# One 1 MB buffer from TensorE's gather slots to VectorE's ring

## The diff under test

VectorE's ring for tile 0 has 7 buffers in place of 6, TensorE has 2 slots in place of 3. The buffer at `arena[6 * D]` changes its owner; the two slots left are `arena[7 * D]` and `gB`. Since `gB` is now slot 1, its first use (by turn 1 rather than turn 2) waits for `xn_ready`. All waits that are counted by `UT0` and `UP` follow; the memory used is the same.

```diff
-UT0, UT1, UT2, UP = 6, 7, 6, 3
+UT0, UT1, UT2, UP = 7, 7, 6, 2
...
-        UX = ring(UT0 * D, 2) + [gB[:, :]]
+        UX = ring(UT0 * D, 1) + [gB[:, :]]
...
-                    elif i == 2:
+                    elif i == UP - 1:
                         pool.wait_ge(s["xn_ready"], 4 * L + 4)
```

## The computation

```python
q = (xn @ w_query).reshape(b, s, PEER_HEADS, 2, PEER_DKEY // 2)
sc = jnp.einsum('bshpc,hpnc->bshpn', q, sub_keys)
s_top, i_top = lax.top_k(sc, K)             # K = 16, 8 heads
...
expert = jnp.take_along_axis(cand_idx, pos, axis=-1)
gate = jax.nn.softmax(best, axis=-1)
...
act = jax.nn.gelu(jnp.einsum('tkd,td->tk', u[e], xt))   # 128 rows of 2048 for each token
return jnp.einsum('tk,tkd->td', g * act, v[e])
```

## Where the time went without the edit

| what | value |
|---|---|
| median of 3 runs | 3008.47 us (3005.03 to 3009.71) |
| profiled execution | 3007.43 us, span 3005.6 us |
| PE / DVE / POOL busy over the span | 77% / 71% / 36% |
| moved by DMA | 1058.78 MB, mean 352 GB/s |
| tile 0 of layer 0 | about 538 to 897 us of the span |
| tile 0 of layer 1 | about 1784 to 2156 us of the span |

### Profiler output for the unedited kernel

One profiled execution on the slowest core, in us unless ns is written; L12 is line 12 of the kernel. 1 busy time (PEld: TensorE's weight loads), 2 busy tenths in 40 slices (PEclk: granted clock), 3 DMA queues, 4 the chain that ended last, 5 costly groups with the idle time before them and its releaser, 6 DMA issues.

```text
span 3005.6 us, 26389 instructions
## 1 busy us (share of the span) xinstructions
PE 2319.2 (77%) x9174; PEld 1707.0 (57%) x9174; DVE 2130.7 (71%) x3110; ACT 824.9 (27%) x2109; POOL 1081.7 (36%) x1028
## 2 busy tenths in 40 slices
PE   8999999778873332799999888788443419999996
PEld 4686545677862332566665557778432316666654
DVE  1242122799999989856666768989998997566667
ACT  1242120112228986100000021212298941000000
POOL 0000000523334333444456624323333334444665
PEclk8999999889985555899999998999755559999998
DMA  5333235899999999899999969999999998999999
GB/s 215 140 112 140 112 116 234 344 413 412 390 389 420 421 416 421 301 410 409 409 409 409 409 265 417 408 411 378 388 421 416 417 420 293 410 409 409 409 409 360
DMA packets 196883, 1058.78 MB, mean 352 GB/s; under 512 B 23952, under 2 KB 24592, under 8 KB 123664
## 3 DMA queue, kind: packets, MB, share of 16 engines
q0 software_dynamic: 147456, 805.37, 66.1%
q1 hardware_dynamic: 49296, 251.74, 21.2%
HBM read 1054.53 MB, written 2.10 MB: 352 GB/s over the span
## 4 chain that ended last, share of the span: by engine, by line
DMA 45%; PE 27%; DVE 20%; issue 3%; POOL 3%; ACT 2%; DVEq 0%; SPq 0%; ACTq 0%; POOLq 0%
DMA arena<-pvg,idx_all 20%; DMA arena<-pu,ints 14%; DVE arena L1311 10%; DMA xnT<-pvg,idx_all 7%; PE bank L1496 7%; DMA arena<-pu,idx_all 4%; PE bank L1581 3%; DVE h L1351 3%; PE bank L1784 3%; PE bank L1733 2%; PE low L1698 2%; PE bank L1791 1%; PE bank L1837 1%; PE low L1687 1%; POOL xnT L543 1%
## 5 line engine op out<-in xcount | busy, mean ns | idle before, releaser
L1311 DVE CUSTOM_DVE_ANT_0 arena<-arena,low 128x2048 f32<-128x2048 f32 x418 | 944.5, 2285 | 93.0 <-DMA arena<-pu,ints 39.9
L1858 PE MATMUL low<-arena 128*128 128x512 f32 x2048 | 901.7, 600 | 31.2 <-DMA arena<-pvd 30.6
L1858 PEld LDWEIGHTS low<-arena 128*128 128x128 f32 x2048 | 601.6, 296 | 331.1 <-DMA arena<-pvd 68.5
L527 POOL DMA_INDIRECT arena<-pu,idx_all x200 | 222.7, 1113 | 862.5 <-DVE idx_all L1280 567.1
L1351 DVE SCALAR_TENSOR_TENSOR h<-arena,cst,h 128x1024 f32<-128x1024 f32 x248 | 318.0, 1285 | 163.8 <-DMA arena<-pvg,idx_all 163.1
L1351 DVE SCALAR_TENSOR_TENSOR h<-xnT,cst,h 128x1024 f32<-128x1024 f32 x248 | 317.6, 1285 | 163.5 <-DMA xnT<-pvg,idx_all 162.3
L1837 PE MATMUL bank<-arena 128*128 128x128 f32 x768 | 194.9, 434 | 294.5 <-ACT arena L846 294.5
L543 POOL DMA_INDIRECT arena<-pvg,idx_all x256 | 280.6, 1096 | 242.9 <-DVE h L1351 177.6
L543 POOL DMA_INDIRECT xnT<-pvg,idx_all x256 | 280.5, 1096 | 238.6 <-DVE h L1351 178.0
L1837 PEld LDWEIGHTS bank<-arena 128*128 128x128 f32 x768 | 167.8, 322 | 322.4 <-ACT arena L846 321.4
L569 ACT ACTIVATE h<-low 128x512 f32<-128x512 f32 x8 | 4.3, 589 | 938.6 <-PE low L1858 938.6
(11 more groups left out here) (256 smaller groups left out, 2182.6 us busy)
## 6 DMA issues: line engine op xcount, KB each, us to landing
arena<-pvd SPq DMA_DIRECT2D x256, 512.0 KB, 6.8
arena<-w_proj SPq DMA_DIRECT2D x22, 2048.0 KB, 7.8
arena<-wq SPq DMA_DIRECT2D x16, 2048.0 KB, 11.9
arena<-w_out SPq DMA_DIRECT2D x9, 2048.0 KB, 7.7
gB<-gains SPq DMA_DIRECT2D x4, 1024.0 KB, 10.1
arena<-pu,ints POOLq DMA_INDIRECT x256, 12.3
xnT<-pvg,idx_all POOLq DMA_INDIRECT x256, 13.8
arena<-pvg,idx_all POOLq DMA_INDIRECT x256, 13.9
```

Source lines behind the costliest of these rows:

```text
L527: nc.gpsimd.indirect_dma_start(U[t][slot], None, pu[L], bass.IndirectOffsetOnAxis(idx_p[:, d:d + 1] if t else row(n), 0)).then_inc(u_got[t ...
L1311: vec.tensor_tensor_reduce(out=u, in0=u, in1=low[:, :] if staged else xns[0], scale=1.0, scalar=0.0, op0=ALU.mult, op1=ALU.add, accum_out= ...
L1858: ins = mm(psum[2 * t + c][:, 0:VH], W[t][:, :, n], vdense[:, n % DR, c * VH:(c + 1) * VH], start=False, stop=n == NK - 1)
```

## Timing with the edit

Change in run time: +4.4%.

The changed kernel takes 3138.73 us (3136.64 to 3140.57, 4 runs) against 3009.01 us of the kernel before (3005.03 to 3009.71, 4 runs): a ratio of 1.0436, 95% interval 1.042 to 1.0453, 129.7 us slower. The profiled execution has a span of 3138.7 us against 3005.6 us.

The account below looks back on a forecast made before the run. Tile 0 was taken as nearly full on DMA (0.99 busy), VectorE (43.69 us) and TensorE (40.97 us of a head's 45); five projections a layer at some 4 us, 40 us over two layers, gave 3045 us, range 3010 to 3080.

Parts of the forecast that it names:

- the direction: Whole kernel: slower by over 0.2%, given chance 0.83; within 0.2% had 0.09.
- order does the harm: Tile 0: bytes stay the same; the loss comes from GpSimd blocking one turn, four rows, earlier, about 757 to 774 us.
- the seventh buffer would not help: Tile 0, VectorE's ring: the added buffer does not help, since its gathers stand behind the blocked one.
- part of the delay is a shift of phase that is paid once: Tile 0: VectorE reaches its row up to 17 us late, but part of that is paid only once.
- 3 to 5 us a head for five heads: Tile 0: each further head loses this as DMA engines run dry and TensorE waits; five projections a layer.
- some 36 us forecast: Whole kernel: the predicted loss, from five projections a layer at some 4 us, 40 us over two layers; 3045 us predicted.
- the blocked gather of the prediction: Tile 0: GpSimd's gather for TensorE's slot blocks from about 757 to 774 us, holding VectorE's rows behind it.
- The rival that I had named: Tile 0: transfers cover the block, seventh buffer cuts waits; some 3 us in each of four stretches, 2996 us; chance 0.08 (faster).
- the block that the prediction foresaw: Tile 0: GpSimd waiting for TensorE's slot across a query projection, from about 757 to 774 us.

## Looking back

### Why the prediction was wrong in size

**The main cause.** The move of one buffer slowed the kernel by 129.7 us because two slots close a ring of waits that three slots leave open. The link that the prediction did not have is the "picks": the products of four TensorE turns lie in one PSUM bank, and VectorE reduces them after three dots of the next head. The ring runs so: TensorE's query projection delays the transposes that free a slot; GpSimd's gather for that slot blocks VectorE's rows behind it in the queue (17.94 us); VectorE's dot comes late (11.56 us), and so do the picks that it does after two more dots; TensorE's next turn, which needs the PSUM bank that the picks free, waits 14.71 us after its first four transposes; and so the next projection is late. One turn of the ring takes 58 us a head, where the kernel before has 46.8 us between projections ((795.22 - 607.85) / 4). Cut by doing the picks ahead of the head's first dot, with two slots still, the kernel took 3025.72 us; cut by issuing VectorE's rows ahead of TensorE's, 3023.71 us; against 3006.49 us of the kernel before timed beside them, that leaves 19.2 and 17.2 of the 130 us.

**Right: the direction, and that order does the harm.** The prediction said that GpSimd would block one turn earlier, for some 17 us in place of 10.70 us, and that the row of VectorE behind it would arrive late. The trace shows 17.94 us and a dot that waits 11.56 us; the row took 7.85 us to arrive, where the prediction had some 11.8 us.

The Trainium skill says in "DMA: Bandwidth & Descriptors", section "Anatomy of one DMA — SWDGE (gpsimd) path", that DMA engines do not wait on semaphores and that a wait is spent on the issuing sequencer before dispatch. This trace agrees: through the 17.94 us no gather behind the blocked one left, while the DMA engines, 0.96 busy from 726 to 744 us, worked off what had been issued before.

**Right: the seventh buffer would not help.** With the slot taken away and VectorE left at 6 buffers, the kernel took 3134.59 us, against 3138.73 us with 7.

**Wrong: "part of the delay is a shift of phase that is paid once".** This is the step that failed. I took VectorE's late row as a delay that the pipeline mostly absorbs after one head, since I followed the path from TensorE to VectorE and not the one back. The picks are the way back: TensorE's next group of four turns cannot get past its first transposes before VectorE has reduced the last group, and VectorE does that after the late row. This wait, 14.1 to 16.0 us, is paid in six heads of each layer. The row for it was in the trace before: TensorE waited 36.3 us for the picks in tile 0 of layer 0, 13.55 us and 14.70 us of it at once.

**Wrong in size: 3 to 5 us a head for five heads.** Between projections it was 11.3 us a head (58.1 against 46.8 us), and the heads after the last projection lost time as well, since the wait for the picks goes on there: from the start of the fifth projection to the end of the tile it is 123.6 us in place of 101.4 us. Without the ring the estimate is nearer: with early picks in both kernels, the moved buffer costs 24.3 us in all (some 36 us forecast) and 2.6 us between projections (47.0 against 44.4 us). There GpSimd still waits 127.4 us for TensorE's two slots in tile 0 of layer 0 (98.4 + 29.0 us), against 12.2 us with three, and the DMA engines are 0.96 busy over the tile. That fits the blocked gather of the prediction, but no run shows that it is all of the 24.3 us.

**The rival that I had named**, transfers in flight covering the blocked time, was half right. They covered the block that the prediction foresaw (0.96 busy from 726 to 744 us, helped by a 2 MB load of query weights issued at 736.82 us). They did not cover the second block of each head, 18.29 us behind the wait for the picks, which the prediction did not have: the DMA engines were 0.07 busy from 766.6 to 772 us. From one projection to the next, stretches of 58 us moved 288 to 351 GB/s, where stretches of 45 us before had moved 380 to 421 GB/s.

### What to carry to other kernels

Before taking a buffer from one of two consumers that share an in-order queue, follow the waits both ways: from the blocked gather to the other consumer's data, and from that consumer back to the one that frees the buffer. If the path closes and too few buffers are left to cover it, the delay can be paid in every round, as here in six heads of each layer. A buffer given to the other side did not help here (3138.73 us with it, 3134.59 us without); a step moved ahead in one engine's order, or a changed order of issue, cut the ring without any memory. When all engines and the DMA fall below full together, and the period is longer than the work of any of them (58 us against 42.86 us of VectorE and 40.08 us of TensorE), such a ring is worth looking for.

### What the runs showed of the hardware

A gather keeps GpSimd some 0.94 us in most rows, but the row issued at 745.25 us landed 7.85 us later; the engine's own row tells nothing of the transfer. The Trainium skill, "Perfetto Trace Analysis", section "Per-instruction lifecycle: what the profiler-reported window actually captures", says that for a DMA the whole movement of data lies outside the profiled window, and this agrees.

TensorE's clock added a little to the ring. Its granted clock is 0.84 over the tile, where it was 0.90 before. After the 14.71 us of idleness it was 0.50 from 766.6 to 772 us, the lower of its two levels (1.2 and 2.4 GHz), and 1.00 from 772.5 us: four transposes took 1.12 us in place of 0.60 to 0.63 us, and turn 12 from its second transposes on lasted 7.6 us (766.67 to 774.30), where the same part of turn 13 lasted 5.0 us (775.74 to 780.74).
